# A hybrid decoder layer on eight cores: shift products spread over earlier key sums, key and value slabs asked earlier, groups moved to a head's first blocks, two buffers for the gate's weights

**Profiler page.** One profiled execution on the slowest core, in us unless ns is written; L12 is line 12 of the kernel. 1 busy time (PEld: TensorE's weight loads), 2 busy tenths in 40 slices (PEclk: granted clock), 3 DMA queues, 4 the chain that ended last, 5 costly groups with the idle time before them and its releaser, 6 DMA issues.

```text
span 3180.7 us, 44336 instructions; the slowest of 8 cores (3160.1 to 3180.7 us)
## 1 busy us (share of the span) xinstructions
PE 2992.6 (94%) x15180; PEld 1430.8 (45%) x15180; DVE 1347.7 (42%) x1801; ACT 994.2 (31%) x1879; POOL 928.4 (29%) x1302
## 2 busy tenths in 40 slices
PE   2797999999999999999799999999899899999998
PEld 1343444444444444444344444444444444444443
DVE  2221788787878787886000322323100022222233
ACT  3541445444444545453122533333211000000111
POOL 0100737474554637372100000000000122222343
PEclk9798999999999999999899999999999999999999
DMA  9874455554444545544513324243688645356862
GB/s 270 240 197 90 64 94 91 91 88 75 75 74 77 73 69 77 77 80 95 89 27 42 45 40 73 47 61 59 119 172 146 170 85 104 73 108 134 207 215 116
DMA packets 458282, 328.57 MB, mean 103 GB/s; under 512 B 191824, under 2 KB 422608, under 8 KB 451536
## 3 DMA queue, kind: packets, MB, share of 16 engines
q0 software_dynamic: 185184, 109.10, 27.9%
q1 hardware_dynamic: 261360, 206.15, 23.8%
q10 hardware_dynamic: 11520, 10.49, 1.1%
HBM read 331.99 MB, written 58.72 MB: 123 GB/s over the span
## 4 chain that ended last, share of the span: by engine, by line
PE 87%; DMA 7%; DVE 3%; issue 2%; ACT 1%; SPq 1%; POOL 0%; DVEq 0%; ACTq 0%; POOLq 0%
PE psall L790 19%; PE psall L993 14%; PE psall L936 14%; PE psall L787 12%; PE psall L897 7%; PE psall L1006 7%; PE psall L969 5%; PE psall L853 4%; PE psall L865 3%; DMA adab<-w_ada 2%; DMA wps<-w_ada 2%; DVE Sb L1356 1%; DMA wpt<-w_ada 1%; DMA wT<-Sb 1%; PE psall L765 1%
## 5 line engine op out<-in xcount | busy, mean ns | idle before, releaser
L790 PE MATMUL psall<-hT,ring 128*128 128x512 bf16 x2944 | 705.6, 382 | 9.1 <-ACT kT L1102 4.2
L787 PE MATMUL psall<-ring,hT 128*128 128x512 bf16 x2048 | 489.3, 380 | 0.3
L936 PE MATMUL psall<-hT,ring 128*128 128x512 bf16 x2048 | 447.2, 379 | 0.0
L790 PEld LDWEIGHTS psall<-hT,ring 128*128 128x128 bf16 x2944 | 284.1, 98 | 338.1 <-issue 22.3
L1356 DVE SCALAR_TENSOR_TENSOR Sb<-dist,psall 128x1024 f32<-128x1024 f32 (+7 forms) x384 | 339.4, 904 | 159.4 <-PE psall L853 143.4
L1156 ACT ACTIVATE Sb<-Sb,nm 128x128 bf16<-128x128 f32 (+15 forms) x256 | 308.6, 1207 | 245.7 <-DVE nm L1360 245.5
L1360 DVE TENSOR_REDUCE nm<-Sb 128x1 f32<-128x128 f32 (+15 forms) x256 | 329.3, 1286 | 26.8 <-DVE Sb L1356 0.5
L936 PEld LDWEIGHTS psall<-hT,ring 128*128 128x128 bf16 x2048 | 199.1, 98 | 234.3
L787 PEld LDWEIGHTS psall<-ring,hT 128*128 128x128 bf16 x2048 | 198.0, 98 | 218.8 <-issue 2.3
L897 PE MATMUL psall<-ring,hT 128*128 128x512 bf16 x1024 | 224.2, 382 | 20.9 <-DMA ring<-w_in 20.9
L853 PE MATMUL psall<-kT,qT 128*128 128x512 bf16 (+3 forms) x640 | 222.0, 347 | 17.1 <-DVE Sb L1356 13.9
(11 more groups left out here) (123 smaller groups left out, 2891.1 us busy)
## 6 DMA issues: line engine op xcount, KB each, us to landing
ring<-w_in POOLq DMA_DIRECT2D x224, 128.0 KB, 3.8
ring<-w_in POOLq DMA_DIRECT2D x20, 1024.0 KB, 19.9
ring<-w_in POOLq DMA_DIRECT2D x9, 2048.0 KB, 26.6
xt<-x SPq DMA_DIRECT2D x16, 1024.0 KB, 11.4
wps<-w_ada SPq DMA_DIRECT2D x16, 1024.0 KB, 11.7
wpt<-w_ada SPq DMA_DIRECT2D x16, 1024.0 KB, 8.4
sg<-sgT SPq DMA_DIRECT2D x64, 256.0 KB, 4.0
xo<-x SPq DMA_DIRECT2D x16, 1024.0 KB, 6.8
```

Of the source, the lines that this page charges most:

```text
L787: ins = pe.matmul(bank(n), lhsT=hT[:, tb, k, r * 128:(r + 1) * 128], rhs=sl[:, k, :], start=(k == 0), stop=(k == DC - 1))
L790: ins = pe.matmul(bank(n), lhsT=sl[:, k, off:off + 128], rhs=hT[:, gr[3], k, :], start=(k == 0), stop=(k == DC - 1))
L936: ins = pe.matmul(p_, lhsT=slab[n % 2][:, k, off:off + 128], rhs=hT[:, 2 * hf + q % 2, k, :], start=(k == 0), stop=(k == DC - 1))
```

**Starting point.**

| | before |
|---|---|
| time, median of 3 runs (lowest to highest) | 3180.5 us (3179.47 to 3180.92) |
| the profiled execution's own time, and its span | 3182.22 us, 3180.7 us |
| spans of the 8 cores | 3160.1 to 3180.7 us |
| granted TensorE clock, mean of a core | 0.980 to 0.983 |
| TensorE busy / VectorE / ScalarE / GpSimd | 94% / 42% / 31% / 29% |
| first key sums (`k_tile`) end, first quad of x tiles 4 to 7 | 97 us, 110.1 us |
| first group of queries begins | 262.1 us |
| TensorE idle in front of a shift product (L739), 187 to 262 us | 3.21, 2.98, 1.52, 5.36, 6.27 us |
| idle in front of group 8, in a quad group, and in front of group 32 | 4.2, 1.3, 3.5 us |
| the tail of the heads ends, value projections begin | 1543.5 us, 1564.4 us |
| 112 matmuls of 128x512 without a gap; a gate product (16 of 128x256) without one | 24.34 us (0.217 each); 1.91 us |

**Reference program.**

```python
D_MODEL, BATCH, SEQ, CHUNK, A_GROUPS, B_HEADS = 2048, 8, 2048, 128, 8, 8

mod = silu(c) @ w_ada + b_ada                      # w_ada: 2048 x 6144
shift, scale, gate = split(mod, 3)
h = rmsnorm(x, norm_gain) * (1 + scale) + shift
a_u, a_v, a_z, q, k, v, z, g_a, g_b = split(h @ w_in, 9)        # 2048 columns each

# branch A: gated spatial mixing in chunks of 128 positions
y_a = gelu(a_u) * (tril(w_spatial) @ layernorm(gelu(a_v)) + b_spatial) * silu(a_z)

# branch B: differential attention, causal, 8 heads, two maps of 128 channels each
p_c = softmax(q_c @ k_c.T / sqrt(128) - slope_h * distance)     # c = 0, 1
y_b = rmsnorm((p_0 - lam * p_1) @ v, subln_gain) * (1 - lam_init) * silu(z)

m = sigmoid(g_a) * (y_a @ w_branch_a) + sigmoid(g_b) * (y_b @ w_branch_b)
out = rmsnorm(x + gate * (m @ w_out), final_norm_gain)
```

**Patch.**

- `UNITS`: the key groups of the second slab (heads 2 and 3) on token block 0 come second instead of third, so groups 4 to 7 need the second slab and no further x tile. They are run before the transposes of block 1; groups 8 to 11 are now those beside these transposes. The second slab is asked before x tile 4's step on GpSimd and behind the 12th scale piece.
- The shift products (`ada(16)` to `ada(31)`) stand behind groups 15 to 29 (`ADA_AT`; two behind group 19) instead of behind groups 18 to 31 and after them; squares, scalings, casts and the first quarter of the shift are put into other places of ScalarE's and VectorE's order.
- `PER_STEP`: the groups of a head's steps are 2 2 1 1 1 2 ... 2 3 3 3 instead of 1 1 1 1 2 ... 2 3 3 3 3.
- The first value slab is asked at the start of the tail instead of behind it.
- `adab` has two buffers instead of one, the gate products stand behind gate groups 12, 19, ..., 61 instead of 7, 14, ..., 56, and the last of their loads is asked before the first merge slab.

```diff
--- before.py
+++ after.py
@@ -149,7 +149,7 @@
     ident_f = at("ident_f", [128, 128], F32, X + 87040)
 
     scbB = at("scbB", [128, DC, 128], BF16, X + 94208)
-    adab = at("adab", [128, DC, 256], BF16, X + 65536)
+    adab = [at("adab%d" % i, [128, DC, 256], BF16, o) for i, o in enumerate((X + 65536, X + 81920))]
     gate_bc = at("gate_bc", [128, D], F32, C)
     ya_s = [at("ya%d" % i, [128, DC, 512], BF16, X + 16384 * i) for i in range(NB)]
     yb_s = [at("yb%d" % i, [128, DC, 512], BF16, RH + 16384 * i) for i in range(NB)]
@@ -172,10 +172,11 @@
 
 
 
-    UNITS = [(0, 0), (0, 1), (1, 0), (1, 1), (0, 2), (0, 3), (1, 2), (1, 3)]
+    UNITS = [(0, 0), (1, 0), (0, 1), (1, 1), (0, 2), (0, 3), (1, 2), (1, 3)]
     NPRE = 48
     PBANK = (0, 1, 5, 6)
-    PER_STEP = (1, 1, 1, 1, 2, 2, 2, 2, 2, 2, 2, 2, 3, 3, 3, 3)
+    PER_STEP = (2, 2, 1, 1, 1, 2, 2, 2, 2, 2, 2, 2, 2, 3, 3, 3)
+    ADA_AT = {15: 1, 16: 1, 17: 1, 18: 1, 19: 2, **{n: 1 for n in range(20, 30)}}
     HK = 4
 
     groups = [("K", 2 * a + q // 2, q % 2, tb) for a, tb in UNITS for q in range(4)]
@@ -343,7 +344,7 @@
         s_gsp = [sem("sgp%d_stored" % i) for i in range(8)]
         s_scB = sem("silu_c_wide")
         s_gb0 = sem("gate_bias_landed")
-        s_adl = sem("ada_gate_landed")
+        s_adl = [sem("ada_gate%d_landed" % i) for i in range(2)]
         s_agm = sem("ada_gate_sums")
         s_agd = sem("ada_gate_done")
         s_ya = [sem("ya%d_loaded" % i) for i in range(NB)]
@@ -596,10 +597,11 @@
                     pool.dma_start(out=slab[0][:, k, :], in_=wsrc(w_in, 4 * D, 512)[:, k, :]).then_inc(s_k01[q], 16)
                 pool.wait_ge(s_mh, 1)
                 for tt in range(NT):
+                    if tt == 4:
+                        pool.wait_ge(s_ada, 12)
+                        load_slab(pool, 1)
                     pool.wait_ge(s_var, tt + 1)
                     pool.tensor_tensor(out=rstd[:, tt:tt + 1], in0=ss[:, tt:tt + 1], in1=mhalf[:, 0:1], op=ALU.pow).then_inc(s_rstd, 1)
-                    if tt == 5:
-                        load_slab(pool, 1)
 
                 def post(n):
                     kind = groups[n][0]
@@ -651,11 +653,13 @@
                     if s < NR:
                         for q in PART_STEP.get(s % NT, []):
                             load_part(pool, 2 + 2 * (s // NT) + (s % NT >= 9) + 2, q)
+                    if s == NR:
+                        load_slab(pool, jnum[("V", 0)])
                     for n in step_groups(s)[:-1]:
                         post(n)
                 post(NGR - 1)
 
-                for i in range(ND):
+                for i in range(1, ND):
                     load_slab(pool, jnum[("V", i)])
                 load_slab(pool, jnum[("A", 0)])
                 for b in range(NB):
@@ -666,11 +670,13 @@
                     load_slab(pool, n)
 
                 def load_ada(i):
-                    if i:
-                        pool.wait_ge(s_agm, i)
+                    if i >= 2:
+                        pool.wait_ge(s_agm, i - 1)
+                    elif i == 0:
+                        pool.wait_ge(s_uzd, 12 * DC)
                     else:
-                        pool.wait_ge(s_uzd, 12 * DC)
-                    pool.dma_start(out=adab[:], in_=wsrc(w_ada, 2 * D + i * 256, 256)).then_inc(s_adl, 16)
+                        pool.wait_ge(s_yast[0], 16 * (DC // 2))
+                    pool.dma_start(out=adab[i % 2][:], in_=wsrc(w_ada, 2 * D + i * 256, 256)).then_inc(s_adl[i % 2], 16)
 
                 load_ada(0)
                 load_ada(1)
@@ -681,8 +687,8 @@
                 load_slab(pool, jnum[("G", 7)])
                 load_ada(5)
                 load_ada(6)
+                load_ada(7)
                 load_slab(pool, jnum[("M", 0)])
-                load_ada(7)
 
                 for i in range(2):
                     pool.wait_ge(s_gst[i], 16 * 6)
@@ -807,34 +813,31 @@
                         h_ready(k)
                         for n in range(4):
                             k_tile(n, k)
+                for n in range(4, 8):
+                    for _m in project(n):
+                        pass
                 for k in range(3):
                     quad(DC + k)
                 for k in range(DC):
                     h_ready(DC + k)
-                    for n in range(4, 8):
+                    for n in range(8, 12):
                         if k == 0:
                             pe.wait_ge(s_ev, n - 3)
                         k_tile(n, k)
                     if k + 3 < DC:
                         quad(DC + k + 3)
                 nq, nP = 2 * DC, 16
-                for n in range(8, 32):
-                    if n == 16:
-                        h_ready(3 * DC - 2)
-                        h_ready(3 * DC - 1)
-                    if n == 20:
-                        h_ready(4 * DC - 2)
-                        h_ready(4 * DC - 1)
+                for n in range(12, 32):
+                    if n in (16, 20):
+                        h_ready(nq - 2)
+                        h_ready(nq - 1)
                     for i, _m in enumerate(project(n)):
-                        if i % 4 == 3 and 12 <= n < 20:
+                        if i % 4 == 3 and n < 20:
                             quad(nq)
                             nq += 1
-                    if n >= 18 and nP < 32:
+                    for _a in range(ADA_AT.get(n, 0)):
                         ada(nP)
                         nP += 1
-                while nP < 32:
-                    ada(nP)
-                    nP += 1
                 for n in range(32, NPRE):
                     for _m in project(n):
                         pass
@@ -948,11 +951,11 @@
 
 
                 def ada_gate(i):
-                    pe.wait_ge(s_adl, 16 * (i + 1))
+                    pe.wait_ge(s_adl[i % 2], 16 * (i // 2 + 1))
                     if i:
                         pe.wait_ge(s_agd, i)
                     for k in range(DC):
-                        ins = pe.matmul(ps[7][:, 0:256], lhsT=scbB[:, k, :], rhs=adab[:, k, :], start=(k == 0), stop=(k == DC - 1))
+                        ins = pe.matmul(ps[7][:, 0:256], lhsT=scbB[:, k, :], rhs=adab[i % 2][:, k, :], start=(k == 0), stop=(k == DC - 1))
                     ins.then_inc(s_agm, 1)
 
                 gq = 0
@@ -970,11 +973,11 @@
                                             start=(k == 0), stop=(k == DC - 1))
                         ins.then_inc(s_gmm, 1)
                         gq += 1
-                        if gq % 7 == 0 and gq // 7 <= NA:
-                            if gq == 7:
+                        if gq % 7 == 5 and gq >= 12:
+                            if gq == 12:
                                 pe.wait_ge(s_scB, 1)
                                 pe.wait_ge(s_uzd, 12 * DC)
-                            ada_gate(gq // 7 - 1)
+                            ada_gate((gq - 12) // 7)
 
 
                 pe.wait_ge(s_agd, NA)
@@ -1111,40 +1114,39 @@
                     h_odd(4 * j + 3)
                 for n in range(4):
                     evac(n)
-                for tt in range(4, 8):
-                    square(tt)
+                square(4)
+                square(5)
+                evac(4)
+                evac(5)
+                square(6)
+                evac(6)
+                square(7)
+                evac(7)
                 for k in range(1, DC, 2):
                     h_odd(DC + k)
                 act.wait_ge(s_lam, 2)
                 act.activation(out=ld[:, 2:4], in_=ld[:, 0:2], func=AF.Exp).then_inc(s_lexp, 1)
                 square(8)
                 square(9)
-                for n in range(4, 8):
+                for n in range(8, 12):
                     evac(n)
-                for q in range(4):
-                    square(10 + q)
-                    evac(8 + q)
+                square(10)
+                square(11)
                 for q in range(4):
                     h_odd(2 * DC + 4 * q + 1)
                     h_odd(2 * DC + 4 * q + 3)
-                    if q < 2:
-                        square(14 + q)
                     evac(12 + q)
+                    square(12 + q)
                 for q in range(4):
                     h_odd(3 * DC + 4 * q + 1)
                     h_odd(3 * DC + 4 * q + 3)
+                    if q != 1:
+                        cast((17, 0, 19, 21)[q])
                     evac(16 + q)
-                    if q == 3:
-                        cast(17)
-                nP = 19
                 for n in range(20, 32):
-                    if n % 2 == 1 and nP < 32:
-                        cast(nP)
-                        nP += 2
+                    if 21 <= n < 30 and n % 2 == 1:
+                        cast(n + 2)
                     evac(n)
-                while nP < 32:
-                    cast(nP)
-                    nP += 2
                 for n in range(32, NPRE):
                     evac(n)
 
@@ -1310,28 +1312,33 @@
```

(29 more changed lines are left out.)

**Outcome.** The edit hardly moved the run time (+0.45%).

The change made the kernel slower: 3196.1 us median (3191.7 to 3201.4) against 3180.9 us, a ratio of 1.0045 with a 95% interval of 1.0033 to 1.0058. The profiled execution spans 3190.2 us on its slowest core (3182.1 to 3190.2 over the eight), with a granted clock of 0.979 to 0.983, against 0.980 to 0.983 before. Some executions of every version run longer, with a lower granted clock on one half of the chip's cores or on both; all ratios here leave those out.

What follows compares the result with a forecast made beforehand. TensorE's fixed order, busy 94% of the span, was taken as the bound, so only closing gaps before matmuls pays. 24 + 23 + 12 + 3 = 62 us off 3180.5 gave about 3119; predicted 3120 us, range 3106 to 3139.

Steps and rivals of the forecast that it cites:

- the value slab: In front of the value projections: asked at the tail's start, its 20.9 us gap and 2.9 us of slow matmuls go, about 24 us.
- the gate products: In adaLN: two buffers, later products and an earlier last load remove 19.5 us of gaps and 3.3 us of slowness, about 23 us.
- the start: Before the query projections: groups 4 to 7 fill a 13.0 us gap, shift products are spread out; net 12 us off.
- the heads: Blocks 0 and 1 with two groups cover 15.8 us of turned-weight waits, VectorE gives 8 to 16 back; net about 3 us off.
- The other side: Second key slab delays the start some 30 us, heads lose 5 us each, tail landings delayed: about 3190 us; slower given 0.02.

**Why the prediction was wrong.**

The prediction was 3120 us, a sum of four terms: 24 us off for the value slab, 23 off for the gate products, 12 off for the start, 3 off for the heads. Two terms held, and two had the wrong sign; the kernel took 3196 us instead of 3181.

**The main cause.** The new start, and the new numbers of projection groups in a head's 16 steps, cost more than the early value slab and the two gate buffers gain. With the start alone changed the kernel took 1.009 times as long (1.006 to 1.0119, about 28 us), with the groups per step alone 1.0079 times (1.0056 to 1.0102, about 25 us), and with the value slab and the gate products alone 0.9866 times (0.9838 to 0.9895, about 43 us less). Together that is +0.35%; +0.45% was measured. Within the start, the new order of the key groups alone, with the second slab asked early for it, made the ratio 1.0078 (1.0039 to 1.0117).

**The value slab: right.** It was said that its gap of 20.9 us and 2.9 us of slow matmuls would go. The value projections now follow the tail without a gap, and their first 80 matmuls take 17.43 us instead of 20.17 us: 20.9 + 2.7. Before and after:

```profile
1564.42 20.17 PE L897 MATMUL psall<-ring,hT 128*128 128x512 bf16 x80 [20.88 <-DMA ring<-w_in]
```

```profile
1600.07 17.43 PE L900 MATMUL psall<-ring,hT 128*128 128x512 bf16 x80
```

The Trainium skill, "TensorE: Matmul & The Clock Gate", "Wait — 56ns, not 53.3ns?", gives for 512 columns about 0.427 us from start to start with the array cold and 0.216 us warm. The trace of the kernel before agrees in the warm case, with 24.34 us for 112 matmuls, 0.217 each.

**The gate products: right.** 23 us were to go, 19.5 of gaps and 3.3 of slow products. From the value projections to the merge the kernel is 26.1 us shorter, 2.7 of them the slow value matmuls above, so 23.4. All eight products now take 1.91 us, and no gap stands in front of any.

**The start: the wrong sign, -12 said, +27.7 measured.** Three steps failed, and a reading.

- The second key slab was estimated to land at 108 us. It was asked at 76.1 us and took 45.5 us to land, so TensorE stood until 121.7 us. Asked at 103.5 us, behind the x tiles, it had taken 27.9 us. The DMA engines were already busy almost all the time in the stretch where it was asked: from 80 to 100 us their share was 0.93 and they moved 308 GB/s before, 1.04 and 279 GB/s after. So the slab had to share them with the other loads: TensorE's wait for the last scale cast grew from 2.38 to 4.88 us, and the first groups ended at 100 instead of 97 us. By the Trainium skill, "DMA: Bandwidth & Descriptors", "Queues, rings and completion order", a DMA engine takes turns between the queues that have work for it, packet by packet. The trace agrees in so far as both loads took longer beside each other: the slab, on GpSimd's queue, 45.5 instead of 27.9 us, and ScalarE's cast of the last scale piece, which comes on SyncE's queue, began at 89.6 instead of 87.2 us.
- The four groups that were moved into the first gap were taken for free. They had a use where they stood: between the transposes of blocks 1 and 2 they gave ScalarE and VectorE 14 us for evacuations, squares and scalings (a square is ScalarE's pass over an x tile for its norm, a scaling VectorE's multiplication of the tile by it). With the order of the key groups alone changed (and the second slab asked early), gaps of 6.1, 2.7 and 2.7 us stood there, where one of 4.2 us had stood, and the granted clock fell to 0.50, that is 1.2 of 2.4 GHz, from 166 to 171 us. The prediction named no price for the place that the groups left.
- The wait for the first shift product was priced at 7 us and came at 7.74; but the same order on ScalarE, each square of x tiles 12 to 15 behind the evacuation of a key group, also closed a ring: the group's end, its evacuation, the square, the scaling, VectorE's next evacuated transpose, TensorE's next transposes. It stopped TensorE by 2.6 us in each of three groups. With the squares and scalings of x tiles 10 to 15 alone put back the kernel's ratio to the one before fell from 1.0045 to 0.9995 (0.9979 to 1.0012), some 16 us.
- The gaps in front of the shift products were taken as 24 us. The rows before have 19.3 (3.21, 2.98, 1.52, 5.36 and 6.27), and after the change 17.2 are left: 14.1 of them now stand behind groups 15 to 18 (7.74, 2.73, 0.94 and 2.73), the other 3.1 farther on. Nor is the net of 12 us the sum of the terms named with it, which would be 19 (13 and 24, less 11 until the slab's landing and 7 for the first shift product).

Groups 12 to 19 show the sum: TensorE took 39.3 us for them before (about 148.6 to 187.9, one shift product included) and 74.1 us after (162.5 to 236.6, with four), and they began 13.9 us later. From there to group 32 it took 53.2 instead of 74.2 us, which is 21 us less, but all ahead of it lost 49, 14.1 of them in the shift products' own gaps. Whether the spread of the shift products pays by itself, with the squares in good places and the key groups in the old order, was not tried. The nearest reading is no proof: with the new order of the key groups, group 32 began at 283.6 us with the shift products early and the squares put back, and at 288.3 us with the shift products late, within the 8 us by which single traces of one start differ.

**The heads: the wrong sign, -3 said, +28.9 measured.** It was said that two groups in blocks 0 and 1 would cover the time in which a DMA turns the combined map, which would pay 16 us, and that VectorE would take 8 to 16 back.

- The cover worked, and its waits went. But with two groups in blocks 0 and 1, one in blocks 2 to 5, and all else as in the kernel before, the kernel took 0.9979 (0.9951 to 1.0007) times as long: 13.9 us of waits for turned weights went, and 12.2 us of waits for VectorE came. The gap moved on to the next engine that was nearly as late.
- VectorE's share was sized well: its waits rose from 13.9 to 28.2 us, 14 us. The reason given, block 12 with two groups and block 4 with one, is not shown for block 12: the 12.2 us came with block 12 left at three groups.
- What was missed, and had no term in the sum, is the turn-over of the two weight slabs. The running sum of the groups is 17 by the end of block 9 instead of 16. A head's 16 value groups use up one slab, so block 9 already starts the next. GpSimd asked the last part of that slab, in two transfers, only when TensorE was in block 9:

```profile
861.14 0.79 POOL L418 DMA_DIRECT2D ring<-w_in  x1 [0.24 <-issue]
861.93 0.73 POOL L419 DMA_DIRECT2D ring<-w_in  x1
```

  TensorE, which needed it at 863.7 us, waited until 866.1. Seven heads had such a gap, 17.7 us together, and the granted clock was lower behind each: 0.57 to 0.60 over the 4 us behind every one of the seven. In this head the rows give 0.70 and then 0.50, which is the lower level, 1.2 of 2.4 GHz.

```profile
866.00:868.00 2.00, 1.88 (x6) 0.70 0.00 0
868.00:870.00 2.00, 2.00 (x7) 0.50 0.78 148
```

  The 5.5 us behind the gap hold the columns of 17.5 matmuls, which are 3.8 us at 0.217 us each, so some 1.7 us more, and by the like clock behind all seven an estimated 12. Gaps and clock together are 30 us, VectorE another 14, less the 15.8 of turned weights: 28, and 28.9 were measured. The run with two groups in blocks 0 and 1 and the turn-over left where it was bears this out: it has no slab gap, nearly the same waits for VectorE as the new groups per step alone (26.1 and 27.2 us), and takes 27 us less from group 32 to the end of the tail.

**The other side.** The sentence on how the forecast could fail named a second key slab that holds back x and the scale pieces, and with them the start, by 30 us, heads that fall behind VectorE by 5 us each, and late landings in the tail, with 3190 us in the end. The start lost 28 us, but only in part through the slab; the heads lost 3.6 us each, about half of that through VectorE (1.8 us each), and most of the rest through the slab and the clock, which the sentence did not name; in the tail nothing was late. That the time came near 3190 us is thus in part luck. The chance of 0.02 given to a slower kernel was far too small: no row stood behind the estimate of when the slab would land, and none had been read for what the moved groups covered.

**What to carry to other kernels.**

Moving work into a gap has two prices beside its own: when its operands can be there, and what it covered where it stood. Four projection groups moved ahead cost 25 us here, as they waited for a slab that the busy DMA engines brought only 10 us sooner, and left the transposes without the time in which other engines prepared them. Where groups per step are shifted, follow the running sum against every buffer that turns over with it: one group earlier needed a slab some 2.5 us before its last parts landed, in each of seven heads. A load asked earlier for a consumer that stays where it is did pay: the slab asked in the tail, 51.7 us ahead of its use, and the second gate buffer gained 43 us together, where the gaps and slow matmuls read before were 24 and 23.

**What the runs showed of the hardware that was not expected.**

The granted clock fell behind short gaps in one place and not in another: behind the seven slab gaps of 2.33 to 2.88 us in the heads it was 0.57 to 0.60 over 4 us, while behind gaps of 1.91 and 2.67 us for turned weights, in the kernel before, it stayed at 1.00. The length of the gap alone does not decide it: with the start alone changed, a gap of 3.24 us for turned weights was followed by 1.00 and one of 3.22 us by 0.60. What else decides it is open; ahead of the slab gap at 866 us TensorE had also waited 0.7 and 0.5 us for VectorE.

A slab of 2 MB asked 27 us earlier landed only 10 us earlier, at 121.6 instead of 131.4 us, with the DMA engines at a share of 1.04 and 1.01 in the two 20 us stretches from 80 us on.
